# Five of eight experts in rounded parts instead of float32

**Trace summary.** The page is one execution under the profiler, slowest core; times in us unless marked ns, Lnnn a source line. Parts: engine busy times, 40 slices in busy tenths (PEclk is TensorE's granted clock), DMA queues, the critical chain, the costliest instruction groups (busy, mean ns, idle before and its releaser), DMA issues.

```text
span 2548.9 us, 42792 instructions
## 1 busy us (share of the span) xinstructions
PE 2310.6 (91%) x17174; PEld 2190.4 (86%) x17174; DVE 905.0 (36%) x1485; ACT 541.8 (21%) x1022; POOL 988.9 (39%) x1397
## 2 busy tenths in 40 slices
PE   8998889899999997999999788878599999999993
PEld 8988867899999987888888678848599999999993
DVE  3674423411011158777777545224101000000004
ACT  2351321310011033333333221232100000111103
POOL 4647535588888947333333007705200000000001
PEclk9999999899999999999999889999699999999996
DMA  7314442222222222122122112440456577788884
GB/s 290 99 59 160 157 158 91 91 84 89 92 83 86 87 91 69 52 62 62 62 62 62 37 44 98 182 182 17 178 182 204 193 249 242 241 257 281 280 288 159
DMA packets 98649, 348.08 MB, mean 137 GB/s; under 512 B 13504, under 2 KB 18752, under 8 KB 93616
## 3 DMA queue, kind: packets, MB, share of 16 engines
q1 hardware_dynamic: 73136, 279.08, 32.6%
q10 hardware_dynamic: 19328, 45.18, 5.2%
q0 software_dynamic: 6016, 21.43, 2.3%
HBM read 319.19 MB, written 26.47 MB: 136 GB/s over the span
## 4 chain that ended last, share of the span: by engine, by line
PE 63%; issue 14%; DVE 9%; POOL 6%; DMA 4%; ACT 3%; ACTq 0%; POOLq 0%; DVEq 0%; SPq 0%
PE ps L554 26%; PE ps L1144 14%; PE ps L1159 8%; PE ps L794 4%; POOL wl L476 3%; DMA raw<-weights 3%; POOL wh L472 2%; PE ps L655 1%; DVE x L1770 1%; PE ps L1005 1%; PE ps L1001 1%; PE ps L984 1%; PE ps L659 1%; PE ps L841 1%; DVE x L1758 1%
## 5 line engine op out<-in xcount | busy, mean ns | idle before, releaser
L472 POOL TENSOR_TENSOR wh<-raw,tab 128x256 fp32r<-128x256 f32 x672 | 439.7, 685 | 806.3 <-PE ps L554 541.2
L476 POOL TENSOR_TENSOR wl<-raw,wh 128x256 fp32r<-128x256 f32 x672 | 521.1, 806 | 0.0
L1144 PE MATMUL ps<-work,raw 128*128 128x128 f32 (+6 forms) x3072 | 424.3, 299 | 13.0 <-DMA raw<-weights 10.6
L1144 PEld LDWEIGHTS ps<-work,raw 128*128 128x128 f32 x3072 | 419.6, 191 | 16.3 <-issue 9.4
L554 PE MATMUL ps<-xh,wh 128*128 128x272 f32 x2048 | 306.1, 300 | 49.0 <-POOL wl L476 17.0
L554 PEld LDWEIGHTS ps<-xh,wh 128*128 128x128 f32 x2048 | 276.7, 195 | 63.6 <-issue 26.1
L554 PE MATMUL ps<-xh,wl 128*128 128x272 f32 x2048 | 297.5, 295 | 0.0
L554 PE MATMUL ps<-xl,wh 128*128 128x272 f32 x2048 | 280.9, 289 | 0.0
L554 PEld LDWEIGHTS ps<-xh,wl 128*128 128x128 f32 x2048 | 275.8, 194 | 1.8 <-issue 0.5
L554 PEld LDWEIGHTS ps<-xl,wh 128*128 128x128 f32 x2048 | 266.1, 189 | 0.0
L523 POOL DMA_DIRECT2D rows_y<-moe_h x8 | 4.3, 540 | 656.9 <-DVE moe_h L2255 656.9
(11 more groups left out here) (378 smaller groups left out, 2987.3 us busy)
## 6 DMA issues: line engine op xcount, KB each, us to landing
raw<-weights SPq DMA_DIRECT2D x488, 512.0 KB, 4.1
moe_h<-cache SPq DMA_DIRECT2D x6, 2048.0 KB, 9.2
moe_h<-cache ACTq DMA_DIRECT2D x4, 2048.0 KB, 15.3
work<-cache SPq DMA_DIRECT2D x4, 2048.0 KB, 8.7
moe_h<-rows_x POOLq DMA_DIRECT2D x14, 512.0 KB, 8.0
rows_x<-lnsq ACTq DMA_DIRECT2D x9, 512.0 KB, 10.9
work<-scratch ACTq DMA_DIRECT2D x16, 272.0 KB, 4.2
work<-cache ACTq DMA_DIRECT2D x2, 2048.0 KB, 10.5
```

Of the source, the lines that this page charges most:

```text
L472: nc.gpsimd.tensor_tensor(flat(h1[:, k0:k1]), flat(r1[:, k0:k1]), one_col, MUL).then_inc(pool_hi, 1)
L476: low = nc.gpsimd.tensor_tensor(flat(l1[:, k0:k1]), flat(r1[:, k0:k1]), flat(h1[:, k0:k1]).bitcast(F), SUB)
L1144: last = mm(ps[:, j // 2, (j % 2) * c:(j % 2 + 1) * c], raw[:, slot % RAW, k, :], M_x[:, r % 2, k, 0:c], start=(k == 0), stop=(k == KT - 1))
```

**Starting point.**

| | us |
|---|---|
| time, median of 3 (lowest, highest) | 2546.24 (2544.56, 2550.89) |
| span of the profiled execution | 2548.9 |
| busy: TensorE products / weight loads | 2310.6 / 2190.4 |
| busy: VectorE / ScalarE / GpSimd | 905.0 / 541.8 / 988.9 |
| windows 1834 to 1905 of the stage: TensorE busy, VectorE, ScalarE | 70.74, 4.44, 5.62 |
| window 2431 to 2500: TensorE busy, VectorE, ScalarE | 66.83, 5.79, 5.55 |

**Reference program.**

```python
def _moe_ffn(x, router, w_gu, w_down):
    logits = (x @ router).astype(jnp.float32)
    top_v, top_i = lax.top_k(logits, TOP_K)          # TOP_K = 2, eight experts
    wts = jax.nn.softmax(top_v, axis=-1)
    gate = jnp.sum(jax.nn.one_hot(top_i, N_EXPERTS, dtype=jnp.float32) * wts[..., None], axis=-2)
    y = jnp.zeros_like(x)
    for e in range(N_EXPERTS):
        y = y + gate[..., e:e + 1] * _swiglu(x, w_gu[e], w_down[e], D_FF_EXPERT)   # 1536
    return y

def _swiglu(x, w_gu, w_down, f):
    gu = x @ w_gu
    return (jax.nn.silu(gu[..., :f]) * gu[..., f:]) @ w_down
```

**Change tried.** For the first five experts each weight tile is split into a high part (ScalarE, a copy into float32r) and a low part (VectorE, a subtraction), into rings of four. The tokens and the hidden layer are held as high and low parts side by side, 2c columns. A product becomes two rounded ones: high weights times both parts, and low weights times the high part. Columns c to 2c of the result are copied by ScalarE and added by VectorE before Silu, and before the turn. GpSimd splits the hidden blocks. A buffer of `raw` comes free when its low part is made. The SyncE queue loads all eight expert numbers ahead of the tiles.

```diff
-            for r in range(NE):
-                e = sp.value_load(R_ki[0:1, r:r + 1], min_val=0, max_val=NE - 1)
-                for q in range(36):
-                    ...
-                    sp.wait_ge(w_used, slot + 1 - RAW)
+            held = [sp.value_load(R_ki[0:1, r:r + 1], min_val=0, max_val=NE - 1) for r in range(NE)]
...
+            with sp.Else():
+                for n in range(RAW, NE * 36):
+                    if n - RAW < WIDE * 36:
+                        sp.wait_ge(m_wl, WL + n + 1 - RAW)
+                    else:
+                        sp.wait_ge(w_used, S_MOE + n + 1 - RAW)
+                    expert_slot(n)
...
+                def hidden_parts(r, f):
+                    c, n = CAPS[r], r * FT + f
+                    own = hidden_of(r)
+                    pool.wait_ge(m_hf, HF + n + 1)
+                    nc.gpsimd.tensor_copy(own[:, f, 0, :], M_hf[:, f % 2, 0:c]).then_inc(m_hp, 1)
+                    pool.wait_ge(m_hp, HP0 + 2 * n + 1)
+                    nc.gpsimd.tensor_tensor(own[:, f, 1, :], M_hf[:, f % 2, 0:c], own[:, f, 0, :].bitcast(F), SUB).then_inc(m_hp, 1)
...
+            def in_parts(bank, rel, k, moving, first, last_one):
+                c = moving.shape[-1]
+                mm(ps[:, bank, 0:2 * c], moe_wh[:, rel % SPLITS, k, :], moving.rearrange("p a c -> p (a c)"),
+                   start=first, stop=False)
+                return mm(ps[:, bank, 0:c], moe_wl[:, rel % SPLITS, k, :], moving[:, 0, :], start=False, stop=last_one)
...
+            def wide_expert(r):                                   # TensorE
+                own, hid, base = rows_of(r), hidden_of(r), r * 36
+                pe.wait_ge(m_xl, XL + KT // 2 * (r + 1))
+                for q in range(24):
+                    f, j = q // 2, q % 2
+                    if j == 0:
+                        if r or f >= 2:
+                            pe.wait_ge(m_sum, SUM + r * FT + f - 1)
+                    ...
+                    pe.wait_ge(m_wl, WL + base + q + 1)
+                    for k in range(KT):
+                        last = in_parts(2 * (f % 2) + j, base + q, k, own[:, k], k == 0, k == KT - 1)
+                    last.then_inc(w_used, 1)
...
+            def high_weights(n):                                  # ScalarE
+                if n < WIDE * 36:
+                    slot = S_MOE + n
+                    act.wait_ge(w_in[slot % RAW], 16 * (slot // RAW + 1))
+                    act.wait_ge(w_used, S_MOE if n < SPLITS else slot + 1 - SPLITS)
+                    s(A(moe_wh[:, n % SPLITS], raw[:, slot % RAW], ACT.Copy), m_wh, WH + n + 1)
+
+            def wide_expert(r):                                   # ScalarE
+                for n in range(24):
+                    high_weights(base + n + SPLITS)
+                    if n % 2 == 0:
+                        continue
+                    f = n // 2
+                    act.wait_ge(w_used, S_MOE + base + n + 1)
+                    s(A(M_half[:, :, 0:c], ps[:, 2 * (f % 2):2 * (f % 2) + 2, c:2 * c], ACT.Copy), m_half, HALF + r * PER + f + 1)
+                    act.wait_ge(m_sum, SUM + e12 + f + 1)
+                    s(A(M_s[:, f % 2, 0:c], M_sum[:, 0, 0:c], ACT.Silu), m_silu, e12 + f + 1)
...
+            def low_weights(n):                                   # VectorE
+                if n < WIDE * 36:
+                    slot = S_MOE + n
+                    dve.wait_ge(m_wh, WH + n + 1)
+                    s(V.tensor_tensor(moe_wl[:, n % SPLITS], raw[:, slot % RAW], moe_wh[:, n % SPLITS].bitcast(F), SUB), m_wl, WL + n + 1)
...
+            def wide_expert(r):                                   # VectorE
+                for n in range(24):
+                    low_weights(base + n + SPLITS)
+                    if n % 2 == 0:
+                        continue
+                    f = n // 2
+                    dve.wait_ge(m_half, HALF + r * PER + f + 1)
+                    if f:
+                        dve.wait_ge(m_silu, e12 + f)
+                    s(V.tensor_tensor(M_sum[:, :, 0:c], ps[:, 2 * (f % 2):2 * (f % 2) + 2, 0:c], M_half[:, :, 0:c], ADD), m_sum, SUM + e12 + f + 1)
+                    dve.wait_ge(m_silu, e12 + f + 1)
+                    if f >= 2:
+                        dve.wait_ge(m_hp, HP0 + 2 * (e12 + f - 1))
+                    s(V.tensor_tensor(M_hf[:, f % 2, 0:c], M_s[:, f % 2, 0:c], M_sum[:, 1, 0:c], MUL), m_hf, HF + e12 + f + 1)
...
+                d = 0
+                for n in range(24, 36):
+                    low_weights(base + n + SPLITS)
+                    if d < KT and n + 1 == 24 + ((d + 1) * FT + KT - 1) // KT:
+                        if d:
+                            turned(r, d - 1)
+                        dve.wait_ge(m_half, HALF + r * PER + FT + d + 1)
+                        ...
+                        s(V.tensor_tensor(M_yt[:, d % 2, 0:c], ps[:, d % 2, 0:c], M_half[:, 0, 0:c], ADD), m_yt, r * KT + d + 1)
+                        d += 1
```

More of the change, by code:

```diff
@@ L30 @@
 ROWS = sum(CAPS)
+WIDE = 5
+SPLITS = 4
 TBANK = (5, 6, 7, 0, 1, 2, 3, 5, 6, 7)
@@ L134, in trunk @@
         at_x = nc.sbuf_base
+        base_x = at_x - 4 * KT * T
         flat = lambda v: v.rearrange("p a b -> p (a b)")
@@ L147, in trunk @@
         work = sb("work", [P, WORK])
+        base_work = nc.sbuf_base - 4 * WORK
         lnsq = sb("lnsq", [P, 2, T])
@@ L155, in trunk @@
         moe_h = nc.alloc_sbuf_tensor_at("moe_h", [P, 2 * FT * T], F, offset=at_h)
+        moe_wh = nc.alloc_sbuf_tensor_at("moe_wh", [P, SPLITS, KT, P], R, offset=at_x)
+        moe_wl = nc.alloc_sbuf_tensor_at("moe_wl", [P, SPLITS, KT, P], R, offset=at_x + 4 * SPLITS * KT * P)
         rows_x = nc.dram_tensor("rows_x", (ROWS, D), F, kind="Internal").ap()
@@ L238, in trunk @@
         m_sent, m_in, m_x, m_xe = sem("m_sent"), [sem("m_in0"), sem("m_in1")], sem("m_x"), sem("m_xe")
+        m_wh, WH = lru_gate_full, 4 * BLK
+        m_wl, WL = lru_gate_ev, 4 * BLK
+        m_half, HALF = lru_act, 4 * BLK
+        m_sum, SUM = lru_dve, 6 * BLK
+        m_xl, XL = lru_ext, 2 * BLK
+        m_hf, HF = lru_conv, 2 * BLK
+        m_hp, HP0 = lru_gelu, 2 * BLK
+        PER = FT + KT
         m_silu, m_h, m_yt, m_tr, m_ye, m_out = (sem("m_silu"), sem("m_h"), sem("m_yt"), sem("m_tr"),
@@ L347, in trunk, with rows_of, hidden_of @@
         M_tri = tk(P)
-        M_x, M_h = tk(2, KT, CMAX), tk(FT, CMAX)
         C_st, C_mv, C_rs, C_nb = tk(NT, 12), tk(NT, 2), tk(NT, 1), tk(NT, 1)
+        M_half, M_sum, M_hf = tk(2, CMAX), tk(2, CMAX), tk(2, CMAX)
+        tk(-(M_hf.offset - work[:, :].offset) % 8)
+        M_x1 = tk(2 * KT * CMAX)
+        M_hs = tk(2 * FT * CMAX)
+        moe_x0 = nc.alloc_sbuf_tensor_at("moe_x0", [P, 2 * KT * CMAX], R, offset=base_x)
+        moe_x1 = nc.alloc_sbuf_tensor_at("moe_x1", [P, 2 * KT * CMAX], R, offset=base_work + 4 * (M_x1.offset - work[:, :].offset))
+        moe_hs = nc.alloc_sbuf_tensor_at("moe_hs", [P, 2 * FT * CMAX], R, offset=base_work + 4 * (M_hs.offset - work[:, :].offset))
+        def rows_of(r):
+            c = CAPS[r]
+            if r < WIDE:
+                return (moe_x0, moe_x1)[r % 2][:, 0:2 * KT * c].rearrange("p (k a c) -> p k a c", a=2, c=c)
+            return (flat(x), M_x1)[r % 2][:, 0:KT * c].rearrange("p (k c) -> p k c", c=c)
+        def hidden_of(r):
+            c = CAPS[r]
+            if r < WIDE:
+                return moe_hs[:, 0:2 * FT * c].rearrange("p (f a c) -> p f a c", a=2, c=c)
+            return M_hs[:, 0:FT * c].rearrange("p (f c) -> p f c", c=c)
         tk = carve(moe_h, 2 * FT * T)
@@ L445, in _, with expert_slot @@
             sp.wait_ge(r_dve, ORDER)
-            for r in range(NE):
-                e = sp.value_load(R_ki[0:1, r:r + 1], min_val=0, max_val=NE - 1)
-                for q in range(36):
-                    slot = S_MOE + 36 * r + q
-                    j = slot % RAW
-                    sp.wait_ge(w_used, slot + 1 - RAW)
-                    sp.dma_start(raw[:, j:j + 1, :, :], I["weights"][ds(e * 36 + (W_MOE + q), 1)].rearrange(
-                        "o p (k c) -> p o k c", k=KT)).then_inc(w_in[j], 16)
+            held = [sp.value_load(R_ki[0:1, r:r + 1], min_val=0, max_val=NE - 1) for r in range(NE)]
+            def expert_slot(n):
+                r, q = divmod(n, 36)
+                j = (S_MOE + n) % RAW
+                sp.dma_start(raw[:, j:j + 1, :, :], I["weights"][ds(held[r] * 36 + (W_MOE + q), 1)].rearrange(
+                    "o p (k c) -> p o k c", k=KT)).then_inc(w_in[j], 16)
+            for n in range(RAW):
+                sp.wait_ge(w_used, S_MOE + n + 1 - RAW)
+                expert_slot(n)
+            sp.wait_ge(r_dve, COUNTED)
+            over = sp.value_load(R_over[0:1, 0:1], min_val=0, max_val=1)
+            with sp.If(over > 0):
+                for n in range(RAW, NE * 36):
+                    sp.wait_ge(w_used, S_MOE + n + 1 - RAW)
+                    expert_slot(n)
+            with sp.Else():
```

(139 more changed lines are left out.)

**Effect.** Run time went up by 3.8%.

The changed kernel takes 2645.98 us (median of 4 runs, 2640.18 to 2654.72) against 2548.56 us beside it: a ratio of 1.0377, with a 95% interval of 1.0351 to 1.0404. It is slower by 97 us.

A forecast was written before the change was run, and what follows sets the result against it. TensorE, nearly always busy, was to gain, partly capped by ScalarE and VectorE waiting on each other: five experts 88 + 85 + 84 + 84 + 83 = 424 us against 456, a gain of 32 us; 2515 us, range 2460 to 2572.

The forecast's parts named there:

- 12 x 1.95 = 23 us: Down part, last 12 tiles of an expert: 1.95 us a tile, 23 us of the 84 us estimated per expert.
- the price of the rounded products: TensorE, first expert: 416 columns about 190 ns, the low product 105 to 130, against 364 ns for a float32 product.
- 4.8 us a pair of tiles: First 24 tiles: ScalarE and VectorE wait on each other, some 4.8 us a pair whatever the width, 58 us an expert.
- what was estimated: Splitting each weight tile: a ScalarE copy of about 1.1 us and a VectorE subtraction of about 1.3 us.
- The way to slower that was named: VectorE subtraction about 1.75 us a tile, pair 5.7, expert about 100, kernel near 2590 us; chance of slower overall 0.23.
- some microseconds were forecast: Expert boundaries: loading the expert numbers once frees a few microseconds at each; the 9.53 us transfer is only partly idle time.

**Why the prediction was wrong.**

The kernel was forecast to go from 2546 to 2515 us, and went to 2646.

- **Main cause, and the step that failed: the down part (the last 12 tiles of an expert) was priced by work and not by order.** The forecast gave it "12 x 1.95 = 23 us", a steady rate with no wait of TensorE in it. As work of one engine the rate is right (VectorE was busy for 115.42 us over 60 such tiles, evictions included, 1.92 us each), but a tile took 4.15 us. The 12 tiles take 44 to 54 us, 249 in all against 150 before, and that is nearly the whole loss. Each of the two engines works its instructions in the order they are written, and there the split of a later tile (a 1.06 us copy, then a 1.25 us subtraction) stood ahead of the eviction of an output block that TensorE was about to turn. TensorE stood at those turns (which put a block back into rows) for 60.6 us in 30 waits of up to 3.1 us, and the products behind them stood with it. With the eviction moved ahead of the split, and no work added or taken away, the down parts took 169 us, the wait at the turn 12.1 us, and the kernel 2569.46 instead of 2645.98 us. That accounts for 80 of the 99 us that the down parts lost.
- The Trainium skill says in "TensorE: Matmul & The Clock Gate", section "Architectural detail: the array is 16× 32×32, not 1× 128×128", that the queues of ScalarE and VectorE are strictly first in, first out. The trace agrees: the eviction's copy of 0.34 us began at 1929.18 us, behind the split that began at 1928.08, though its block was done before either began.
- **A second price of the same waits, not in the forecast: the clock.** After some of the stands at a turn TensorE ran for microseconds at a granted clock of 0.50, 1.2 GHz, with a pair of products every 0.56 us instead of 0.30. Over the down parts the clock was 0.81 to 0.90 (1.00 before) and TensorE's busy time 178 us (150 before). With the waits mostly gone the clock was 0.91 to 1.00 and the busy time 147 us, so the clock followed the waits. Of the 80 us won by the new order, 31 are this busy time and 48 the standing itself. The Trainium skill's page "TensorE: Matmul & The Clock Gate", section "HAM oscillation — how this bites in real kernels", tells of a kernel whose TensorE starts each burst slow after a wait for a transfer. The trace agrees in the effect, with the 0.50 after the turn; here the waits are for an eviction and at most 3.1 us long.
- **Right: the price of the rounded products.** Forecast were 0.30 us for a pair (416 and 208 columns) in place of 0.364; the trace has 0.30, and 0.25 for 288 and 144 columns. TensorE itself gained where the expert is wide, and broke even at 144 columns (0.246 us before); the loss isn't in the products.
- **Right: the up part is held by a loop of the two engines.** The up part is the first 24 tiles of an expert. Forecast were 4.8 us a pair of tiles, whatever the width; measured 4.97 in one round, 4.8 to 5.3 by expert. So the up parts won 15 us in the first two experts, lost 9 us in the three narrower ones, and in sum went from 306 to 300 us. With the eviction moved alone they took 293 us; with the sum of a hidden block moved ahead of the split as well, 274 us, and the kernel took 2536.35 us, 0.66% less than before: the change can win a little, but not in the order it was written in.
- **Right on sizes, wrong on the risk.** The copy and the subtraction cost what was estimated (1.06 and 1.25 us). The way to slower that was named, a subtraction of 1.75 us for a tile, didn't come; the one that came wasn't named.
- **Small terms.** The first expert began 9.6 us later, which the forecast left out: its buffers come free early, and tiles five to eight then travel beside the scatter of the tokens' rows. With those tiles held back it began 4.1 us late, and the kernel took 2636.92 us. The last transfer of that scatter took 8.09 us with the hold, 12.71 to 13.94 us in three profiles without it, and 6.28 us before; so these tiles account for some 5 us of the 9.6, as far as one profile with the hold can show. Loading the expert numbers first, alone, did nothing (2553.75 against 2550.12 us), where some microseconds were forecast.

**What to carry to other kernels.**

When preparation of later data is put onto the engines that also evict, ask at each eviction what stands ahead of it in that engine's program, and how many products TensorE has left until it needs the block; the sum of busy times doesn't tell. Write what TensorE waits for next ahead of what it needs several tiles later. A wait that shows at one instruction (a turn that took 0.11 us in the kernel before) stops all that is behind it on TensorE, and here it was paid a second time in the clock.

**What the runs showed of the hardware that was not expected.**

- In the five experts TensorE's waits behind its first product were at most 3.1 us long and a few microseconds apart in the down parts, and it fell to 1.2 GHz again and again (0.50 granted from 1918.70 to 1924.10 us, behind waits of 1.7 and 3.0 us). With the waits at the turn down from 60.6 to 12.1 us in all, three of the five down parts ran at a clock of 1.00.
- Rounded products of 144 columns alternating with ones of 288 came every 0.25 us a pair. In the kernel before, a float32 product of 144 columns took two records of a piece of 24 in 2.95 us (chain of waits), 2 x 0.123 = 0.246 us: at this width the rounded parts save nothing on TensorE, while at 208 columns they save 0.30 against 0.364 us.
